# Per-engine step orders in the mixers, and two of four output slots among the attention units

### What is the reference?

```python
h = rms_norm(x, mix_norm[l])
pa, pb, pc, pd = jnp.split(h @ w_in[l], IN_SPLITS, axis=-1)
ya = neighbourhood_mixer(pa, ...)   # each: norms, scores, softmax, values, rms_norm
yb = mla_mixer(pb, ...)             # has a second, low-rank projection first
yc = diff_mixer(pc, ...)
yd = gqa_mixer(pd, ...)
x = x + jnp.concatenate([ya, yb, yc, yd], axis=-1) @ w_out[l]
x = x + 0.5 * swiglu(rms_norm(x, ffn2_norm[l]), ...)
```

### What does the change do?

PE keeps `ORDER`, rearranged; ACT walks `ORDER_ACT` and DVE `ORDER_DVE`. Rounding of the slot two ahead becomes a step of its own (`ahead`) in the lists of ACT and DVE. The output slots of A and B move among the attention units of B, C and D. As `acc` holds scores there, they go through the two `pj` banks, four fills a slot, and DVE adds every fill to `xT` at once. The normed outputs of A and B are put into `br_hi` and `br_lo` (free after the low-rank projection), since `hT_hi` and `hT_lo` are still read by projections. Only C and D still sum in `acc`.

```diff
-ORDER = [("proj", 0), ("proj", 1), ("norm", "A"), ("proj", 4), ("prep", "A"), ("proj", 3), ("norm", "latent"),
...
-         ("score", 4), ("score", 5), ("prep", "D"), ("soft", 4), ("probs", 4), ("pv", 4), ("soft", 5),
-         ("probs", 5), ("pv", 5), ("score", 6), ("score", 7), ("turn", "D"), ("soft", 6), ("soft", 7),
-         ("probs", 6), ("prep", "yA"), ("norm", "yB"), ("probs", 7), ("pv", 6), ("pv", 7), ("norm", "yC"),
-         ("yturn", "A"), ("score", 8), ("score", 9), ("soft", 8), ("prep", "yB"), ("prep", "yC"),
-         ("soft", 9), ("probs", 8), ("probs", 9), ("pv", 8), ("pv", 9), ("yturn", "B"), ("norm", "yD"),
-         ("prep", "yD"), ("yturn", "C"), ("wout", "A"), ("wout", "B"), ("yturn", "D"), ("wout", "C"),
-         ("wout", "D")]
+ORDER = [("proj", 0), ("proj", 1), ("proj", 3), ("proj", 4), ("turn", "A"), ("proj", 5), ("score", 0), ("score", 1),
+         ("latent", 0), ("proj", 6), ("proj", 2), ("latent_up", 0), ("probs", 1), ("probs", 0), ("turn", "C"),
+         ("pv", 0), ("pv", 1), ("score", 2), ("score", 3), ("proj", 7), ("probs", 2), ("proj", 9), ("probs", 3),
+         ("proj", 8), ("turn", "B"), ("yturn", "A"), ("pv", 2), ("pv", 3), ("score", 4), ("score", 5), ("probs", 4),
+         ("wout", "A"), ("pv", 4), ("probs", 5), ("score", 6), ("pv", 5), ("score", 7), ("yturn", "B"),
+         ("turn", "D"), ("probs", 6), ("wout", "B"), ("probs", 7), ("pv", 6), ("pv", 7), ("score", 8), ("score", 9),
+         ("probs", 8), ("pv", 8), ("probs", 9), ("yturn", "C"), ("pv", 9), ("wout", "C"), ("yturn", "D"),
+         ("wout", "D"), ...]
+ORDER_DVE = [("means", 0), ("ahead", ("proj", 0)), ("ahead", ("proj", 1)), ("norm", "A"), ("ahead", ("proj", 3)),
...
+             ("pv", 2), ("pv", 3), ("score", 4), ("yturn", "A"), ("norm", "D"), ("score", 5), ("wout", "A"),
+             ("prep", "D"), ("soft", 4), ("pv", 4), ("soft", 5), ("score", 6), ("ahead", ("wout", "A")), ("pv", 5),
+             ("norm", "yB"), ("score", 7), ("prep", "yB"), ("yturn", "B"), ("soft", 6), ("soft", 7), ("wout", "B"),
...
+            def out_pairs(f0, wv, c0):
+                for d in range(DC):
+                    f = f0 + d // 2
+                    if d % 2 == 0:
+                        bank = begin_pj(f)
+                    for c in range(2):
+                        ins = product(bank[:, d % 2, :], wv(c, d * P, (d + 1) * P), (br_hi[:, c0 + c, :], br_lo[:, c0 + c, :]),
+                                      c == 0, c == 1, begins=(c + d == 0))
+                    if d % 2:
+                        ins.then_inc(pj_full[f % 2], 1)
...
-                        out_cols(wv, 2 * "ABCD".index(k), first, last)
+                        if k in "AB":
+                            out_pairs(pj_[step], wv, 2 * "AB".index(k))
+                        else:
+                            out_cols(wv, 2 * "ABCD".index(k), first, last)
...
+                        if k in "AB":
+                            for q in range(4):
+                                f, two = pj_[step] + q, slice(2 * q, 2 * q + 2)
+                                wait_pj_full(dve, f)
+                                if k == "B":
+                                    wait_pj_free(dve, pj_[("wout", "A")] + q)
+                                dve.tensor_tensor(xT[:, two, :], pj[f % 2], xT[:, two, :], ALU.add).then_inc(pj_free[f % 2], 1)
```

More of the change, by code:

```diff
@@ new lines @@
+ORDER = [("proj", 0), ("proj", 1), ("proj", 3), ("proj", 4), ("turn", "A"), ("proj", 5), ("score", 0), ("score", 1),
[5 more added lines that the diff above has]
+         ("probs", 8), ("pv", 8), ("probs", 9), ("yturn", "C"), ("pv", 9), ("wout", "C"), ("yturn", "D"),
+         ("wout", "D"), ("norm", "A"), ("norm", "latent"), ("norm", "C"), ("norm", "B"), ("norm", "yA"),
+         ("norm", "D"), ("norm", "yB"), ("norm", "yC"), ("norm", "yD")]
@@ new lines @@
+ORDER_ACT = [("ahead", ("proj", 0)), ("proj", 0), ("proj", 1), ("ahead", ("proj", 1)), ("norm", "A"),
+             ("ahead", ("proj", 3)), ("ahead", ("proj", 4)), ("proj", 3), ("proj", 4), ("ahead", ("proj", 5)),
+             ("norm", "latent"), ("turn", "A"), ("proj", 5), ("score", 0), ("score", 1), ("latent", 0), ("proj", 6),
+             ("norm", "C"), ("ahead", ("proj", 6)), ("ahead", ("proj", 2)), ("proj", 2),
+             ("ahead", ("latent_up", 0)), ("latent_up", 0), ("probs", 1), ("probs", 0), ("norm", "B"),
+             ("turn", "C"), ("score", 2), ("score", 3), ("ahead", ("proj", 7)), ("ahead", ("proj", 9)),
+             ("probs", 2), ("proj", 7), ("probs", 3), ("norm", "yA"), ("ahead", ("proj", 8)), ("proj", 9),
+             ("turn", "B"), ("proj", 8), ("norm", "D"), ("yturn", "A"), ("score", 4), ("score", 5),
+             ("ahead", ("wout", "A")), ("probs", 4), ("probs", 5), ("score", 6), ("norm", "yB"), ("score", 7),
+             ("yturn", "B"), ("turn", "D"), ("probs", 6), ("probs", 7), ("ahead", ("wout", "B")), ("score", 8),
+             ("probs", 8), ("norm", "yC"), ("score", 9), ("probs", 9), ("yturn", "C"), ("norm", "yD"),
+             ("ahead", ("wout", "C")), ("yturn", "D")]
@@ new lines @@
+ORDER_DVE = [("means", 0), ("ahead", ("proj", 0)), ("ahead", ("proj", 1)), ("norm", "A"), ("ahead", ("proj", 3)),
+             ("prep", "A"), ("ahead", ("proj", 4)), ("ahead", ("proj", 5)), ("norm", "latent"), ("prep", "latent"),
+             ("score", 0), ("score", 1), ("latent", 0), ("soft", 0), ("norm", "C"), ("ahead", ("proj", 6)),
+             ("ahead", ("proj", 2)), ("prep", "C"), ("soft", 1), ("ahead", ("latent_up", 0)), ("norm", "B"),
+             ("pv", 0), ("pv", 1), ("score", 2), ("score", 3), ("soft", 2), ("soft", 3), ("ahead", ("proj", 7)),
+             ("prep", "B"), ("norm", "yA"), ("ahead", ("proj", 9)), ("prep", "yA"), ("ahead", ("proj", 8)),
+             ("pv", 2), ("pv", 3), ("score", 4), ("yturn", "A"), ("norm", "D"), ("score", 5), ("wout", "A"),
+             ("prep", "D"), ("soft", 4), ("pv", 4), ("soft", 5), ("score", 6), ("ahead", ("wout", "A")), ("pv", 5),
+             ("norm", "yB"), ("score", 7), ("prep", "yB"), ("yturn", "B"), ("soft", 6), ("soft", 7), ("wout", "B"),
+             ("pv", 6), ("pv", 7), ("score", 8), ("score", 9), ("norm", "yC"), ("soft", 8), ("pv", 8),
+             ("prep", "yC"), ("soft", 9), ("yturn", "C"), ("pv", 9), ("norm", "yD"), ("ahead", ("wout", "B")),
+             ("prep", "yD"), ("ahead", ("wout", "C")), ("yturn", "D")]
@@ L116, in pj_fills @@
 def pj_fills(step):
+    if step in (("wout", "A"), ("wout", "B")):
+        return 4
     return {"proj": 1, "tproj": 1, "zproj": 1, "latent_up": 4, "gate": 1, "branch": 1}.get(step[0], 0)
@@ L219, in handover_gain, with y_half @@
             return col(l, (K_FFN1, K_MIX, K_FFN2)[j] + k)
+        def y_half(late, early, m, c):
+            return (early if m < 2 else late)[:, 2 * m + c, :]
         def is_final(hv):
@@ L282, in build @@
         pj2, tr2, _, _ = number(ORDER2, pj_end, tr_end, pj_fills, tr_fills)
-        PREP_SET = [s[1] for s in ORDER if s[0] == "prep" and s[1][0] != "y"]
-        YNORM_SET = [s[1][1] for s in ORDER if s[0] == "prep" and s[1][0] == "y"]
+        PREP_SET = [s[1] for s in ORDER_DVE if s[0] == "prep" and s[1][0] != "y"]
+        YNORM_SET = [s[1][1] for s in ORDER_DVE if s[0] == "prep" and s[1][0] == "y"]
         U = len(UNITS)
@@ L737, in _ @@
                     elif kind == "wout":
-                        first, last = step == MIX_SLOTS[-4], step == MIX_SLOTS[-1]
+                        first, last = k == "C", k == "D"
                         if first:
@@ L933, in gain_out_y @@
                     for c in range(2):
-                        ins = act.activation(hT_hi[:, 2 * m + c, :],
+                        ins = act.activation(y_half(hT_hi, br_hi, m, c),
                                              tr[(f0 + m) % 2][:, 2 * c:2 * c + 2, :].rearrange("p a b -> p (a b)"),
@@ L1040, in _ @@
                     act.wait_ge(t5_out, 16)
-                for step in ORDER:
+                for step in ORDER_ACT:
                     kind, k = step
+                    if kind == "ahead" and k != MIX_SLOTS[-1]:
+                        look_ahead(SLOT_OF[k], l)
                     if kind == "proj":
                         c0, w = IN_BLOCKS[k]
-                        look_ahead(SLOT_OF[step], l)
                         if step == ORDER[0]:
@@ L1059, in _ @@
                     elif kind == "latent_up":
-                        look_ahead(UP_AT, l)
                         for j in range(4):
@@ L1080, in _ @@
                         gain_out_y(l, tr_[step] - g, K_BETA, [g])
-                    elif kind == "wout":
-                        if step != ORDER[-1]:
-                            look_ahead(SLOT_OF[step], l)
                     elif kind == "score":
@@ L1390, in gain_out_y @@
                         ins = dve.scalar_tensor_tensor(
-                            hT_lo[:, j, :], tr[(f0 + m) % 2][:, 2 * c:2 * c + 2, :].rearrange("p a b -> p (a b)"),
```

(13 more changed lines are left out.)

### Where does the old version spend its time?

The page is one execution under the profiler, slowest core; times in us unless marked ns, Lnnn a source line. Parts: engine busy times, 40 slices in busy tenths (PEclk is TensorE's granted clock), DMA queues, the critical chain, the costliest instruction groups (busy, mean ns, idle before and its releaser), DMA issues.

```text
span 1317.6 us, 24755 instructions
## 1 busy us (share of the span) xinstructions
PE 1265.6 (96%) x10500; PEld 1239.5 (94%) x10500; DVE 841.5 (64%) x1059; ACT 640.0 (49%) x850; POOL 78.7 (6%) x57
## 2 busy tenths in 40 slices
PE   6999999988999999999999997999999999999997
PEld 6999999978999999999999996899999989899995
DVE  5766677775676666876667686476666754446665
ACT  4433346754543334533335764453333554766542
POOL 1110011210000000000000211000000000000000
PEclk9999999986999999999999995799999999999999
DMA  8876665320565655566665530256655655415542
GB/s 287 219 227 206 191 224 172 114 87 2 182 200 193 191 191 192 170 199 195 194 219 163 166 132 12 65 165 219 192 191 191 200 178 174 128 58 168 176 152 105
DMA packets 169514, 220.33 MB, mean 167 GB/s; under 512 B 5280, under 2 KB 152480, under 8 KB 169312
## 3 DMA queue, kind: packets, MB, share of 16 engines
q1 hardware_dynamic: 165680, 213.66, 50.8%
q0 software_dynamic: 2080, 2.48, 1.0%
q10 hardware_dynamic: 1680, 3.13, 0.7%
HBM read 218.15 MB, written 3.42 MB: 168 GB/s over the span
## 4 chain that ended last, share of the span: by engine, by line
PE 86%; ACT 6%; DVE 5%; issue 1%; DMA 1%; SPq 0%; POOLq 0%; POOL 0%; DVEq 0%; ACTq 0%
PE pj L433 12%; PE pj L437 12%; PE pj L436 12%; PE acc L437 8%; PE acc L436 8%; PE acc L433 8%; PE tr L433 6%; PE tr L437 6%; PE tr L436 6%; PE acc L616 4%; ACT probs L994 2%; ACT w_hi L875 1%; PE tr L608 1%; DVE w_lo L1186 1%; PE tr L586 1%
## 5 line engine op out<-in xcount | busy, mean ns | idle before, releaser
L1186 DVE TENSOR_TENSOR w_lo<-raw,w_hi 128x2048 fp32r<-128x2048 f32 (+2 forms) x206 | 459.4, 2230 | 241.7 <-ACT w_hi L875 240.3
L875 ACT ACTIVATE w_hi<-raw 128x2048 fp32r<-128x2048 f32 (+2 forms) x206 | 381.2, 1854 | 395.3 <-PE pj L433 142.0
L433 PE MATMUL pj<-hT_hi,w_hi 128*128 128x256 f32 x992 | 277.2, 279 | 3.0 <-DVE w_lo L1186 2.4
L437 PE MATMUL pj<-hT_hi,w_lo 128*128 128x256 f32 x992 | 275.8, 278 | 0.0
L436 PE MATMUL pj<-hT_lo,w_hi 128*128 128x256 f32 x992 | 275.7, 278 | 0.0
L437 PE MATMUL acc<-act_hi,w_lo 128*128 128x256 f32 x704 | 194.3, 276 | 0.0
L433 PE MATMUL acc<-act_hi,w_hi 128*128 128x256 f32 x704 | 194.3, 276 | 0.0
L436 PE MATMUL acc<-act_lo,w_hi 128*128 128x256 f32 x704 | 194.3, 276 | 0.0
L433 PEld LDWEIGHTS pj<-hT_hi,w_hi 128*128 128x128 f32 x992 | 187.5, 189 | 4.5 <-DVE w_lo L1186 2.6
L436 PEld LDWEIGHTS pj<-hT_lo,w_hi 128*128 128x128 f32 x992 | 187.3, 189 | 0.0
L437 PEld LDWEIGHTS pj<-hT_hi,w_lo 128*128 128x128 f32 x992 | 187.1, 189 | 0.0
(11 more groups left out here) (212 smaller groups left out, 1989.6 us busy)
## 6 DMA issues: line engine op xcount, KB each, us to landing
raw<-in_w_in SPq DMA_DIRECT2D x47, 1024.0 KB, 5.3
raw<-in_ffn_w_up SPq DMA_DIRECT2D x44, 1024.0 KB, 5.3
raw<-in_ffn_w_down SPq DMA_DIRECT2D x44, 1024.0 KB, 5.0
raw<-in_ffn_w_gate SPq DMA_DIRECT2D x43, 1024.0 KB, 5.4
raw<-in_w_out SPq DMA_DIRECT2D x12, 1024.0 KB, 4.9
raw<-in_w_proj_a SPq DMA_DIRECT2D x4, 512.0 KB, 3.5
raw<-in_w_proj_b SPq DMA_DIRECT2D x4, 512.0 KB, 3.9
raw<-in_w_proj_c SPq DMA_DIRECT2D x4, 512.0 KB, 3.4
```

The lines of the kernel that those rows point to most:

```text
L433: ins = pe.matmul(out, lhs[0], rhs[0], start=first, stop=False, **kw)
L437: return pe.matmul(out, lhs[1], rhs[0], start=False, stop=last, **kw)
L875: act.activation(w_hi[r % RING][:, 0:w], raw[r % RING][:, 0:w], ACT.Copy).then_inc(hi_set, 1)
L1186: dve.tensor_tensor(w_lo[r % RING][:, 0:w], raw[r % RING][:, 0:w], w_hi[r % RING][:, 0:w].bitcast(F32), ALU.subtract).then_inc(lo_set, 1)
```

### How long did it take before?

| what | before |
|---|---|
| median of 3 runs | 1319.37 us (1311.88 to 1321.9) |
| profiled execution | 1319.89 us |
| its span | 1317.6 us |
| PE busy | 1265.6 us (96%) |
| DVE busy | 841.5 us (64%) |
| ACT busy | 640.0 us (49%) |
| mean granted PE clock | 0.968 |

### What was expected?

A chain of waits in the mixers' attention units, not PE's work, was taken as the bound; 10.8 - 3.2 - 2 + 4.6 = 10.2 us a layer, 20 us in all, gave 1299 us, range 1281 to 1316.

### Did it help?

Slower: a run takes 0.80% more time than it did.

| | before | after |
|---|---|---|
| median, same rounds | 1321.02 us (20 runs, 1307.38 to 1330.24) | 1327.74 us (20 runs) |
| ratio to before | 1 | 1.0080, 95% interval 1.0055 to 1.0106 |
| profiled execution | 1319.89 us | 1328.33 us |
| its span | 1317.6 us | 1326.0 us |
| mean granted PE clock | 0.968 | 0.979 |

The kernel became 0.8% slower; 1299 us was predicted, with 1281 to 1316 as range. One of the 20 executions after took 3216.63 us and is left out of the ratio. Single executions of one kernel differ by up to 1.7% along with their granted clock, so kernels are compared by the ratios, and traces by what repeats in both mixers.

What follows compares the result with a forecast made beforehand.

Steps and rivals of the forecast that it cites:

- the tail loses 10.8 us a layer: Output matmuls at each mixer's end: moving two of four slots, 96 matmuls at 0.112 us each, takes 10.8 us off.
- about two waits for exponentials, twice 3.81 or 7.6 us, hide the moved matmuls: Attention units: of the 10.8 us moved in, waits at 3.81 us a unit hide 7.6 us and 3.2 us remain.
- DVE's additions put 2 us on the chain: Attention units: eight added additions a layer cost DVE up to 7.0 us, of which 2 us lengthen the chain of waits.
- the clock gives back 4.6 us a layer: Attention units: output matmuls hold PE's clock up; one 47-matmul stretch back at 0.112 instead of 0.21 us each saves 4.6 us.
- the engines' own orders cost nothing: New orders of the engines: their look-aheads move the same roundings, so nothing was counted for them.
- The way to a slower kernel: Attention units: 96 matmuls take 20.2 us, 12.6 on the chain, plus DVE's 7.0; 8.8 us a layer lost, 1337 us; slower 0.09.
- the 32 slow matmuls in 6.72 us: Attention units: matmuls the forecast called scores, 0.21 us each, part of the chain ahead of the first output matmul.

### Why was the prediction wrong?

The main cause of the slower kernel: under the new lists PE waits longer in the mixers than before, and mostly for DVE. PE's idle time rose from 10.7 to 19.1 us in each mixer, of which 13.6 us in the first are waits for DVE, where before nearly all were for ACT; the higher clock gave back only 4.4 and 5.3 us of busy time. Part of that is shown to be DVE's queue: leaving out 4.9 us a layer of DVE's work on the attention group D (gains and rotation) makes the changed kernel 9.8 us faster, and leaves the kernel before as it was (ratio 0.9987, interval 0.9955 to 1.0020).

In the sum of the forecast PE's waits were to shrink by 5.6 us a mixer (7.6 us filled by moved matmuls, less 2 us for DVE's additions), and they grew by 8.4. Of that the new orders alone make 5.3 and the moved slots 3.1 us, as the kernel with the new orders and all four output slots at the end shows. By steps:

- **That the tail loses 10.8 us a layer** was near: the first tail went from 24.2 to 15.4 us. The rest came back at its end. Behind the transposes of D's output no output slot is left to cover their evacuation, so PE waits 1.9 us for it ahead of the last slot, which then runs in 7.3 us, at a clock of 0.76, where the slot ahead of it took 5.6.
- **That about two waits for exponentials, twice 3.81 or 7.6 us, hide the moved matmuls** is the step that failed. It took ACT's time for PE's: 3.81 us is what ACT needs for the exponentials of two attention units, not of one, and in the kernel before PE was idle for only 1.7 us of them, so two such stretches had 3.3 us to fill (the one that held more had 2.6 of 4.0). A's slot (its 48 matmuls) does fill a wait: with all output slots put back at the end under the new orders, PE waits 5.0 us for the transposed weights of the attention, and 1.0 us with A's slot there. B's slot filled next to nothing; with B's slot alone put back at the end PE's idle time fell by 3.5 and 2.5 us a mixer, and the kernel took 1327.31 us, the same time. And A's slot opened a new wait: DVE stays at it until PE has made all its four fills, 4.4 us, then prepares D for 6.8 us, and frees the bank that the seventh unit's scores need only after that. PE waits 5.15 us there.
- **That DVE's additions put 2 us on the chain** had the right sign and counted the wrong thing. The eight of a layer are 5.5 us of busy time (0.69 each, not up to 7.0 in all), but what matters is where they stand: with two of A's four additions done behind D's preparation, and no work taken away, the kernel took 1320.80 us (ratio 1.0031) instead of 1327.74 (1.0080).
- **That the clock gives back 4.6 us a layer** held by its number: PE's busy time fell by 4.4 and 5.3 us with the same matmuls. That the moved matmuls did it is not shown by the traces, as it was also 4.3 and 2.7 us lower with all slots put back at the end. The granted clocks of all executions speak for it: 0.970 to 0.979 in 19 of the changed kernel, 0.962 to 0.971 in ten with the slots put back, 0.964 to 0.976 in 44 of the kernel before.
- **That the engines' own orders cost nothing** was wrong, and of the growth of the waits it is the larger part. With all four output slots put back at the end, the orders alone gave a ratio of 1.0108 (1.0069 to 1.0146) and 5.3 us more idle time a mixer. About 1.5 us of it lies among the projections, where PE idles 2.6 instead of 1.1 us; one cause of it is in the last section. In the attention units PE waits 3.8 us for DVE's norms at the transposes of B's and C's outputs, where it had no such wait before, and other waits became longer or shorter. No run took these waits apart.
- **The way to a slower kernel** that was named was matmuls at half clock with DVE's additions on the chain. The first half is not what happened: A's 48 matmuls took 6.1 us, B's 7.5, not 10.1 each. The waits for DVE are nearer to its second half.

One more reading was wrong and changes nothing in the sum: the 32 slow matmuls in 6.72 us, called scores in the forecast, multiply the transposed weights with the values.

It wasn't that D's preparation merely stands in the wrong place of the list: moved behind B's slot, with D's transposes moved too, the kernel took 1335.47 us, as PE then waited 5.3 us for it at D's transposes. Two things stay open: whether the moved slots alone are a small gain or a small loss under these orders, and which of the new places in the lists cost the 5.3 us.

### What carries over to other kernels?

Work that is to fill one engine's wait must not hold another engine whose queue comes next on the chain: an engine that drains a double-buffered bank stands there at the pace of the one that fills it, and everything behind it in its own list is late. So when a matmul group moves into a chain, look for what its drain is placed ahead of, and let the drains that nobody waits for run later. When a wait is to be filled, take its length from the idle time of the engine that is to be filled, not from the busy time of the one it waits for. And before work is taken from a tail, see what it was covering there.

### What did the runs show of the hardware?

A GpSimd (POOL) operation on 128x2 numbers takes 0.7 us by itself and four times that beside a certain DVE operation. The root of the mixer's first norm and that of D's output norm, timeline of the kernel before:

```profile
205.37 0.72 POOL L1676 TENSOR_TENSOR xr<-xr,half 128x2 f32<-128x2 f32 x1 [26.47 <-DVE xr L1238]
...
323.38 0.70 POOL L1701 TENSOR_TENSOR stat<-stat,half 128x2 f32<-128x2 f32 x1 [16.01 <-DVE stat L1177]
```

The same two on the timeline of the kernel after, each with the DVE operation beside it:

```profile
206.22 2.28 DVE L1228 TENSOR_TENSOR w_lo<-raw,w_hi 128x2048 fp32r<-128x2048 f32 x1
206.39 2.71 POOL L1723 TENSOR_TENSOR xr<-xr,half 128x2 f32<-128x2 f32 x1 [26.56 <-DVE xr L1280]
...
336.99 2.29 DVE L1228 TENSOR_TENSOR w_lo<-raw,w_hi 128x2048 fp32r<-128x2048 f32 x1
337.04 2.80 POOL L1748 TENSOR_TENSOR stat<-stat,half 128x2 f32<-128x2 f32 x1 [5.27 <-DVE stat L1219]
```

In both cases POOL ends 0.6 us after DVE's rounding of weights does, as if it had begun only then. The new DVE list puts a look-ahead directly behind the step that feeds POOL; the first of these is followed by a wait of PE of 0.97 us for the first projection's evacuation, which needs that root. The Trainium skill states such a rule in "SBUF — State Buffer", section "SBUF: two separate sides": a DVE operation with two SBUF inputs and a GpSimd operation that reads SBUF exclude each other at a shared port pair for the whole instruction. By that rule POOL waits out the rest of the rounding, and the trace agrees: 0.70 becomes 2.80 us beside 2.29 us. In the first mixer four of POOL's eleven operations are longer than before, by 7.5 us in all, and each of the four runs beside such a rounding; the second mixer has the same sum. That makes up POOL's 15.1 us of additional busy time. The second root shown has a part in a wait of PE too. DVE waits 0.59 us for it and takes up the next rounding, 2.29 us, only then, and the evacuation that PE waits for ahead of the last output slot stands behind that in DVE's list:

```profile
339.87 0.69 DVE L1381 TENSOR_TENSOR hn<-hn,stat 128x512 f32<-128x512 f32 x1 [0.59 <-POOL stat L1748]
340.60 2.29 DVE L1228 TENSOR_TENSOR w_lo<-raw,w_hi 128x2048 fp32r<-128x2048 f32 x1
...
343.91 0.36 PE L463 MATMUL acc<-hT_hi,w_hi 128*128 128x256 f32 x1 [1.93 <-DVE hT_lo L1432]
```
